# Another schedule for weight conversions and zero-tile stores in a hybrid Fourier / RG-LRU block

**Profile.** How to read it: one execution, slowest core, us unless ns; L and a number is a source line. 1 busy time by engine, 2 the same in 40 slices (tenths; PEclk the granted TensorE clock), 3 DMA queues, 4 the chain that set the end, 5 groups by cost and what they waited for, 6 DMA issues and landing times.

```text
span 2498.8 us, 36115 instructions; the slowest of 8 cores (2476.1 to 2498.8 us)
## 1 busy us (share of the span) xinstructions
PE 2205.8 (88%) x11076; PEld 1088.0 (44%) x11288; DVE 1745.8 (70%) x2069; ACT 1251.6 (50%) x2143; POOL 583.7 (23%) x960
## 2 busy tenths in 40 slices
PE   1785689888998977989989999998999899999996
PEld 1442434433444433445544555554444455555443
DVE  1675658887788776777759888872347988885234
ACT  2664778887888882344454434441114343443101
POOL 1000022211222100332341233224131223323222
PEclk9997799999999998999989999999999999999998
DMA  8646299999988568999963444547994444444884
GB/s 166 177 127 179 93 180 156 159 165 158 178 155 179 156 194 204 208 277 266 268 176 105 117 127 124 136 109 202 298 277 130 113 117 127 121 133 116 249 280 152
DMA packets 299579, 428.14 MB, mean 171 GB/s; under 512 B 82000, under 2 KB 207824, under 8 KB 299136
## 3 DMA queue, kind: packets, MB, share of 16 engines
q1 hardware_dynamic: 193920, 307.32, 43.7%
q0 software_dynamic: 105472, 118.50, 26.1%
HBM read 316.30 MB, written 130.13 MB: 179 GB/s over the span
## 4 chain that ended last, share of the span: by engine, by line
PE 66%; ACT 6%; issue 5%; DMA 5%; DVE 2%; SPq 2%; POOL 0%; DVEq 0%; ACTq 0%; POOLq 0%
PE ps L1622 23%; PE ps L832 12%; PE ps L1680 11%; PE ps L1652 7%; PE ps L1313 4%; PE ps L1302 3%; PE ps L809 2%; PE ps L1295 2%; SPq L1568 2%; DMA row_s<-GC 1%; PE ps L1323 1%; DMA XQ<-x 1%; ACT LR L896 1%; DMA gate_s<-GR 1%; ACT L896 1%
## 5 line engine op out<-in xcount | busy, mean ns | idle before, releaser
L1622 PE MATMUL ps<-H,rgn 128*128 128x512 bf16 (+1 forms) x3435 | 625.8, 341 | 6.2 <-ACT U L1741 0.9
L1622 PEld LDWEIGHTS ps<-H,rgn 128*128 128x128 bf16 x3520 | 300.1, 98 | 341.3 <-issue 5.1
L1955 POOL DMA_DIRECT2D PB<-P x480 | 254.4, 600 | 583.8 <-DVE P L1875 496.0
L1846 DVE SCALAR_TENSOR_TENSOR ACG<-DU,TAP,ACG 128x1008 f32<-128x1008 bf16 (+1 forms) x224 | 280.6, 1253 | 1.7
L1846 DVE SCALAR_TENSOR_TENSOR ACV<-DU,TAP,ACV 128x1008 f32<-128x1008 bf16 (+1 forms) x224 | 280.6, 1253 | 0.8
L1741 ACT ACTIVATE U<-ps 128x512 bf16<-128x512 f32 x240 | 142.1, 600 | 276.2 <-PE ps L1622 241.7
L1652 PE MATMUL ps<-UT,DG 128*128 128x512 bf16 x960 | 228.5, 396 | 21.0 <-DMA UT<-U 12.2
L1875 DVE SCALAR_TENSOR_TENSOR P<-ps,FBQ,GTG 128x512 bf16<-128x512 f32 x120 | 89.6, 747 | 149.0 <-ACT GTG L1785 95.7
L1652 PEld LDWEIGHTS ps<-UT,DG 128*128 128x128 bf16 x960 | 136.5, 146 | 100.4 <-issue 32.5
L1766 ACT ACTIVATE DU<-ps 128x512 bf16<-128x512 f32 x112 | 82.7, 742 | 154.9 <-PE ps L1622 154.7
L1794 ACT ACTIVATE JUNKN<-XR 128x1024 bf16<-128x1024 f32 x32 | 33.5, 1048 | 237.1 <-DVE XR L1906 237.1
(11 more groups left out here) (190 smaller groups left out, 3686.4 us busy)
## 6 DMA issues: line engine op xcount, KB each, us to landing
UT<-U SPq DMA_DIRECT2D x480, 70.1 KB, 2.3
gate_s<-GR SPq DMA_DIRECT2D x128, 256.0 KB, 7.6
GG<-gate_s SPq DMA_DIRECT2D x64, 512.0 KB, 8.4
DG<-dg_s SPq DMA_DIRECT2D x60, 512.0 KB, 5.4
rgn<-wu_s SPq DMA_DIRECT2D x44, 512.0 KB, 7.2
rgn<-wd_s SPq DMA_DIRECT2D x40, 512.0 KB, 8.7
wdh<-wd_s SPq DMA_DIRECT2D x40, 512.0 KB, 7.7
XA<-x SPq DMA_DIRECT2D x8, 2048.0 KB, 10.9
```

Of the source, the lines that this page charges most:

```text
L1622: ins = e.matmul(o, lhsT=panel[:, kc, wi * 128:wi * 128 + 128], rhs=rhs, start=kc == 0, stop=kc == 7)
L1846: ins = e.scalar_tensor_tensor(out=a, in0=src[:, r0 + lo:r0 + hi, c0 + dc:c1 + dc], scalar=w, in1=a, op0=ALU.mult, op1=ALU.add)
L1955: e.dma_start(out=PB[32 * g:32 * g + 32, p_chunk(k), 512 * p:512 * p + 512], in_=P[p_buffer(k)][p:128:4, g, :]).then_inc(*inc("p_dmax" if ...
```

**Starting point.**

| what | value |
|---|---|
| median of 3 runs | 2507.14 us (2503.17 to 2721.24) |
| profiled execution | 2500.4 us; span 2498.8 us on the slowest core |
| busy, share of the span | PE 88%, DVE 70%, ACT 50%, POOL 23% |
| RG-LRU stage | about 316 to 960 us; a head of it 78.3 us (454.63 to 532.97, the same piece of the chain) |
| `dg_s<-ZERO` | x30, 512 KB each, 5.4 us to landing, 631.5 to 914.6 us; issue of the last two at 914.01 |
| `XA<-x` | x8, 2048 KB, 10.9 us to landing; issued 52.3 to 163.4 us, every 18.5 us |
| `gate_s<-GR` | x128, 256 KB each, 7.6 us to landing |
| `wu_s<-w_up`, `wd_s<-w_down` | x16, 704 KB, 29.2 us; x22, 256 KB, 13.1 us to landing |

**Task.**

```python
def reference(x, c, ctx, ...):                       # per batch element: x (4096, 1024)
    h_lat = modulate(x, norm1_g, sh1, sc1)           # RMSNorm, scale and shift
    z_f, z_x, z_y, z_g = split_in(h_lat @ w_in)      # 512, 1024, 1024 and 2048 columns
    hf, hb = lru_scans(z_x, *lru_p, h0_lat)          # conv1d, gates, two scans, 8 heads of 128
    f = fourier_mix(z_f) @ w_fourier                 # real part of the 2-D DFT
    r = ((hf + hb) * gelu(z_y)) @ w_lru_out
    g_f, g_r = split(sigmoid(z_g), 2)
    x = x + g1 * ((g_f * f + g_r * r) @ w_o)
    u = dwconv2d(modulate(x, norm2_g, sh2, sc2) @ ffn_w_up)   # 3x3 depthwise, 5632 channels
    gate, val = split(u, 2)
    x = x + g2 * ((gelu(gate) * val) @ ffn_w_down)
    return rms_norm(x, final_g)
```

**Change tried.** The conversions are spread otherwise: before, pieces 2w and 2w + 1 in quarter w (w = 0 to 23); now piece w in quarters 0 to 25, and beside it piece 17 + w in quarters 9 to 30. The zero tiles, two in each of the quarters 15 to 29 before, are stored on the same SyncE queue in the normalisation (12 tiles, three behind each of four x loads) and in the Fourier stage behind the ZZ loads (18 tiles).

```diff
+    def sp_zero(q, first, last):
+        q.wait_ge("zero0", 1)
+        for d in range(first, last):
+            q.e.dma_start(out=dg_s.ap()[d].rearrange("p (r f) -> p r f", r=4),
+                          in_=ZERO[:].unsqueeze(1).broadcast_to([128, 4, 512])).then_inc(*inc("dg_zero", 16))
+
     def sp_a(q):
...
             e.dma_start(out=XA[(blk + 1) % 2][:], in_=x_v[blk]).then_inc(*inc(f"xa{(blk + 1) % 2}", 16))
             if blk >= 3:
                 keep(blk - 3)
+            if blk >= 4:
+                sp_zero(q, 3 * (blk - 4), 3 * (blk - 3))
...
     def sp_f(q):
...
         for i in range(4):
             e.dma_start(out=ZZ[:, 8 * i:8 * i + 8, :], in_=z1_r[:, 8 * i:8 * i + 8, :]).then_inc(*inc(f"f_z{i}", 16))
+        sp_zero(q, 12, 2 * NPC)
...
     def pool_l(q):
...
-            convert(2 * w)
-            convert(2 * w + 1)
+            if w < 26:
+                convert(w)
+            if 9 <= w < 31:
+                convert(17 + w)
...
     def sp_l(q):
...
-            if 15 <= w < 15 + NPC:
-                q.wait_ge("zero0", 1)
-                for d in range(2 * (w - 15), 2 * (w - 15) + 2):
-                    e.dma_start(out=dg_s.ap()[d].rearrange("p (r f) -> p r f", r=4),
-                                in_=ZERO[:].unsqueeze(1).broadcast_to([128, 4, 512])).then_inc(*inc("dg_zero", 16))
```

**Predicted.** The prediction took the RG-LRU chain through TensorE and ScalarE, 78.3 us a head, as the bound, with only waits for late stores to shorten. Its terms, 4 + 4 - 2 + 2 = 8 us off 2507.1, gave 2499 us, range 2486 to 2512.

**Effect.** Change in run time: -0.6%.

| | before | after |
|---|---|---|
| ten runs beside each other, undisturbed ones | 2502.2 to 2508.3 us (and two of 2515 and 2526) | 2486.5 to 2495.3 us |
| median of all ten | 2507.64 us | 2509.86 us |
| ratio after / before | | 0.994, 95% interval 0.9923 to 0.9958 |
| profiled execution | 2500.4 us, slowest span 2498.8 us | 2495.28 us, slowest span 2493.7 us |

The change is faster by 0.6%, about 15 us of 2507. Five of the ten runs after had two to eight cores at a lower granted clock and took 2524 to 2736 us, which lifts the median of all ten; the ratios of this document leave such runs out.

What follows compares the result with a forecast made beforehand.

Steps and rivals of the forecast that it cites:

- Head 3 wins 4 us: RG-LRU stage, head 3: Pool hands over one large and one small piece, not up to two of the largest; 4 us won.
- most of the zeros lie off the path: RG-LRU stage: a store that lands in time costs nothing, so most of the 15.7 MB of zeros costs nothing.
- Head 0 wins 3 to 6 us: RG-LRU stage, head 0: three conversions instead of six run beside the gate store that took 10.80 us; 3 to 6 us won.
- less 2 us for late y stores: Fourier stage: 18 zero tiles after the ZZ loads may make the y stores come 10 us later; 2 us charged on average.
- The merge starts 2 us earlier: Merge's start: the last 1 MB of zeros ahead of its first loads goes, three small conversions come; 2 us won.
- The normalisation costs nothing: Normalisation: 12 zero tiles add some 8 us of transfers to an 18.5 us block with a 10.9 us load; 0 us.
- the better case: Fourier stage: at 294 GB/s the 9.4 MB of zeros need 32 us and just fit the empty queues.
- 8 us were forecast: Whole kernel: head 3, head 0, y stores and merge, 4 + 4 - 2 + 2 = 8 us off 2507.1.

**Why the prediction was right, and where a step of it missed.**

**The main cause.** In the RG-LRU stage heads 1 to 6 take 78.3 us each by compute. In the traces, where the clock is not held down, they take longer only in or just behind heads in which the DMA engines' busy share is over 1, and the wait found there is for a store that lands too late for its buffer. Before, all sixteen large pieces of `w_up` went out in heads 1 to 3, with a DMA share of 1.07 and 1.06 in heads 1 and 2 of core 4. A result store that ScalarE's gelu waits for landed 41 us after its issue there, seven of the eight cores show that wait in head 2 (2.7 to 4.6 us), and the heads lost 4.7 us together, mean of the cores (6.5 us on six cores of a second trace). After, the share on core 4 is 0.63 to 0.92 and every head from 1 to 6 takes 78.3 us on every core. Both halves of the change are needed. With the conversions spread alone, the zero tiles fell beside them: the share rose to 1.11 in heads 4 and 5, heads 5 and 6 took 80.0 and 87.0 us, and the kernel stood at 1.0027 of before. With the zeros moved alone, heads 2 and 3 kept their loss (5.5 us in all). With half the zeros back in the finished change the loss was 0.8 us. And with the zeros moved and the conversions still two a quarter, but one large beside one small, the loss was gone and the ratio was 0.992 (0.9887 to 0.9953), as good as that of the change (0.994). The sum can do it by itself: with the conversions spread alone no more than three large pieces were handed over at once, and heads 5 and 6 ran long. Whether six at once added to the loss of head 2 before is not shown, as every run that thinned that group also lowered the share of the head.

The Trainium skill, in "DMA: Bandwidth & Descriptors", section "Issuing engines are not separate DMA queues", says that transfers started by ScalarE, SyncE or GpSimd run on the same 16 DMA engines and interleave, whichever engine started them. The traces agree: SyncE's store that took 41 us to land was issued right behind six pieces that Pool had issued.

**Head 3 wins 4 us.** The size held: 4.7 us in the first trace. The place was read from the slowest core alone, where 3.0 us of it lay in head 3; on the other seven cores it was head 2 above all, and the transfer waited for there was not the gate store but the result store. The reason, large pieces handed over close together, was right, but they lay earlier than was said: of the eight pieces of head 3's quarters only two are large, while Pool handed over eight large ones in head 2 on core 4, six of them within little over 4 us. That most of the zeros lie off the path, as was said, needs a limit: it holds for the zeros as they stood before, not for zeros beside the new order of conversions, where they cost 10 us. The prediction did not see that the halves depend on each other.

**Head 0 wins 3 to 6 us, less 2 us for late y stores.** This step failed. Head 0 took 76.9 us in the median of the cores before, after, and in all six kernels of the study, whether six or three conversions went out at its start; in the mean it went from 77.0 to 77.6 us. The wait at its gate stores is there, but it is short and on few cores: the store that took 10.80 us in the chain before held ScalarE up for 1.8 us, the head took 0.6 us more than the median on that core, and on six of the eight cores no engine waited as long as 0.5 us for a store in head 0. So there was little to win. The charge for the y stores was not needed in the median either: the last of them landed 16.6 us after the issue of the first before and 16.7 us after. Single cores did lose: on the slowest core after, the gate store took 13.28 us, ScalarE waited 4.3 us and head 0 took 80.9 us, 4.0 more than the median; in the second trace of the change another core took 82.6 us. A core with a head 0 over 80 us stands in both traces of the change and in that of the conversions alone (80.3 us), where no zeros had been moved, and in none with two conversions a quarter (77.7 us at most, four traces). So zeros in the Fourier stage are not needed for it; its cause was not tried.

**The merge starts 2 us earlier.** The direction held, the size was too small. From the start of head 7 until the merge's first block is put together the kernels with zeros in front took 108.9, 111.7, 107.6 and 109.1 us (before twice, conversions alone, half the zeros), mean 109.3; those without took 107.8, 104.2, 103.8 and 106.5 us (after twice, zeros alone, large and small pieces in pairs), mean 105.6: 3.7 us, with each group 4 us wide. In the first trace of before and of after alone it was 1.1 us, and by the first product that ScalarE evicts in the ConvFFN nothing was left of it (434.5 us from head 7's start before, 435.8 after). The row store itself did not get shorter, 34.89 us against 32.11; it was issued 6 us earlier in the slowest core's trace, 4 us counted from the start of head 7.

**The normalisation costs nothing.** Held: its last Fourier projection was copied out at 204.2 us, where it had been 203.8. The Fourier stage took the 18 tiles at 346 GB/s, faster than the 294 GB/s on which the better case rested.

**The sum.** 8 us were forecast and the ratio says 15, interval 11 to 19. That the sum came near is in part luck: head 0 gave nothing of its 2 us, and the heads behind it and the merge gave more than their 4 and 2. The heads give 5 to 7 us and the merge's start about 4, which is 9 to 11. The mean over the eight cores, which does not hang on which core is slowest, fell by 8.0 us when the two kernels ran beside each other again (2485.6 to 2477.6 us, in runs with every core's granted clock over 0.96), which the heads and the merge cover. In the same runs the slowest core gained 11.6 us (2499.3 to 2487.7 us), since it stood 13.7 us over the mean before and 10.1 us after. Why the cores lie closer together is open.

**What to carry to other kernels.**

Look at the DMA share of each period (here, of each head) and at the sum of everything that runs there: in heads 1 to 6 nothing was lost here with a share up to 0.96 in each, two of eight cores lost time in the trace in which two heads running stood at 0.99 to 1.08, and every core did in the traces in which they stood at 1.04 to 1.15. Moving one stream can push another over the edge. A queue that hands over its work early turns "two pieces a quarter" into six at once: mix large and small pieces between two of its waits. And before a wait in the chain is priced, time the same period on every core and beside its neighbours: a wait in a period of the usual length has nothing to give.

**What was not expected of the hardware.**

The cost of an overload is steep and can come late. With half the zeros back, heads 4 and 5 had DMA shares of 0.99 to 1.08 over the cores (means 1.03 and 1.04), and the eight cores lost 0.8 us in the mean; with all of them there and the conversions spread the means were 1.10 and 1.12, and they lost 10.3 us. The head with the highest share is not the one that pays most (on core 4, conversions alone: 1.11 in head 4 with no loss, 0.97 in head 6 which took 87 us). It is not always late: with half the zeros back, core 0 lost 4.5 us in head 4, at a share of 1.03 behind a head of 0.95. The head that stalls also shows a lower granted clock in its mean: 0.94 of the full 2.4 GHz on core 4, in head 2 before and in head 6 with the conversions alone, where on that core every head of the usual length shows 1.00; TensorE had stood idle in both while ScalarE waited for a store.
